# Contiguous 16 KB runs for expert weights, with strided matmul reads, in a two-layer block with mixture of experts

### What does this kernel compute?

```python
def expert_block(args):
    xb, e = args
    return (jax.nn.silu(xb @ w_gate[e]) * (xb @ w_up[e])) @ w_down[e]
# w_gate, w_up: (layers, 32, 1024, 512); w_down: (layers, 32, 512, 1024), float32
```

### What does the change do?

The weights are read from DRAM with another order of the inner channels. Partition p of a gate or up buffer held channels p, 128 + p, 256 + p and so on, eight runs of 512 values; now it holds channels 8p to 8p + 7, one run of 4096 values. Partition p of a down buffer now holds hidden channels 4p to 4p + 3. To match, the transposes of the rows take every eighth channel, and strip j of the gate and up matmuls reads hidden channels j, j + 4, j + 8 and so on, values 16 bytes apart, where it read 128 neighbours. The down matmuls read as before. The norm ahead of the experts keeps six row buffers instead of five.

```diff
-KEPT = 5
+KEPT = 6
...
-        gate_src = ins["moe_w_gate"][layer].rearrange("e (k p) f -> e p k f", p=P)
-        up_src = ins["moe_w_up"][layer].rearrange("e (k p) f -> e p k f", p=P)
-        down_src = ins["moe_w_down"][layer].rearrange("e (k p) d -> e p k d", p=P)
+        gate_src = ins["moe_w_gate"][layer].rearrange("e (p k) f -> e p k f", p=P)
+        up_src = ins["moe_w_up"][layer].rearrange("e (p k) f -> e p k f", p=P)
+        down_src = ins["moe_w_down"][layer].rearrange("e (p k) d -> e p k d", p=P)
...
                     for k in range(KD):
-                        last = pe.transpose(ps[:, X_LOW + k // 4, (k % 4) * n:(k % 4 + 1) * n], xs[0:n, e % 2, k * P:(k + 1) * P], core.c("ident", n)[:, 0:n])
+                        last = pe.transpose(ps[:, X_LOW + k // 4, (k % 4) * n:(k % 4 + 1) * n], xs[0:n, e % 2, :].rearrange("r (c k) -> r k c", k=KD)[:, k, :], core.c("ident", n)[:, 0:n])
...
                             last = pe.matmul(ps[strip(j), bank, cols].rearrange("p (a c) -> p a c", a=2), xT[:, e % 2, k, strip(g)],
-                                             wgu[e % 3][:, :, k, j * FQ:(j + 1) * FQ], start=k == 0, stop=k == KD - 1)
+                                             wgu[e % 3][:, :, k, :].rearrange("p a (f q) -> p q a f", q=QUARTERS)[:, j, :, :], start=k == 0, stop=k == KD - 1)
```

More of the change, by code:

```diff
@@ L717, in moe @@
         room = sb("room", [P, KD * TA])
-        gate_src = ins["moe_w_gate"][layer].rearrange("e (k p) f -> e p k f", p=P)
-        up_src = ins["moe_w_up"][layer].rearrange("e (k p) f -> e p k f", p=P)
-        down_src = ins["moe_w_down"][layer].rearrange("e (k p) d -> e p k d", p=P)
+        gate_src = ins["moe_w_gate"][layer].rearrange("e (p k) f -> e p k f", p=P)
+        up_src = ins["moe_w_up"][layer].rearrange("e (p k) f -> e p k f", p=P)
+        down_src = ins["moe_w_down"][layer].rearrange("e (p k) d -> e p k d", p=P)
         wr = sb("router_w", [P, KD, ROUTER])
         br = sb("router_b", [P, ROUTER])
-        gu_in0, gu_in1, gu_in2, down_in0, down_in1, down_in2, router_in, kept0, kept1, kept2, kept3, kept4 = held.enter_context(
-            signals(nc, "gu_in0 gu_in1 gu_in2 down_in0 down_in1 down_in2 router_in kept0 kept1 kept2 kept3 kept4"))
-        gu_in, down_in, kept = [gu_in0, gu_in1, gu_in2], [down_in0, down_in1, down_in2], [kept0, kept1, kept2, kept3, kept4]
+        gu_in0, gu_in1, gu_in2, down_in0, down_in1, down_in2, router_in, kept0, kept1, kept2, kept3, kept4, kept5 = held.enter_context(
+            signals(nc, "gu_in0 gu_in1 gu_in2 down_in0 down_in1 down_in2 router_in kept0 kept1 kept2 kept3 kept4 kept5"))
+        gu_in, down_in, kept = [gu_in0, gu_in1, gu_in2], [down_in0, down_in1, down_in2], [kept0, kept1, kept2, kept3, kept4, kept5]
         def loads(sp):
@@ L1176, in _ @@
                         for k in range(KD):
-                            last = pe.transpose(ps[:, X, k * ROWS:(k + 1) * ROWS], xb[:, k * P:(k + 1) * P], core.c("ident", ROWS)[:, 0:ROWS])
+                            last = pe.transpose(ps[:, X, k * ROWS:(k + 1) * ROWS], xb[:, :].rearrange("r (c k) -> r k c", k=KD)[:, k, :], core.c("ident", ROWS)[:, 0:ROWS])
                         last.then_inc(x_turned, 1)
@@ L1183, in _ @@
                                 last = pe.matmul(ps[strip(j), GU, 0:2 * FQ].rearrange("p (a c) -> p a c", a=2), xT[:, k, :],
-                                                 wgu[:, :, k, j * FQ:(j + 1) * FQ], start=k == 0, stop=k == KD - 1)
+                                                 wgu[:, :, k, :].rearrange("p a (f q) -> p q a f", q=QUARTERS)[:, j, :, :], start=k == 0, stop=k == KD - 1)
                         last.then_inc(gu_sum, 1)
```

### Where does the old version spend its time?

The page is one execution under the profiler, slowest core; times in us unless marked ns, Lnnn a source line. Parts: engine busy times, 40 slices in busy tenths (PEclk is TensorE's granted clock), DMA queues, the critical chain, the costliest instruction groups (busy, mean ns, idle before and its releaser), DMA issues. The chain is left out here.

```text
span 4053.4 us, 92891 instructions
## 1 busy us (share of the span) xinstructions
PE 3309.0 (82%) x41217; PEld 2039.0 (50%) x41217; DVE 1195.8 (30%) x2883; ACT 776.1 (19%) x1859; POOL 416.6 (10%) x455
## 2 busy tenths in 40 slices
PE   4999997899886399877888777779766749999997
PEld 2445644455444145456666666335433424474574
DVE  2123113411111620045445454542111131062263
ACT  1011001000000211144444443011000010161152
POOL 0000000000000100044334332000000000000000
PEclk7999998899988699879889899789988879999998
DMA  7851113799998612100000001258999943112010
GB/s 272 299 208 42 58 42 125 273 391 381 377 373 296 175 67 77 51 21 11 19 19 19 19 19 52 86 215 299 384 384 386 387 158 119 65 43 69 26 43 26
DMA packets 307450, 646.20 MB, mean 159 GB/s; under 512 B 41229, under 2 KB 82029, under 8 KB 306540
## 3 DMA queue, kind: packets, MB, share of 16 engines
q1 hardware_dynamic: 265796, 575.83, 39.1%
q10 hardware_dynamic: 29848, 33.05, 2.3%
q0 software_dynamic: 11408, 31.37, 2.3%
HBM read 602.69 MB, written 45.23 MB: 160 GB/s over the span
## 5 line engine op out<-in xcount | busy, mean ns | idle before, releaser
L1023 PE MATMUL banks<-w_gate_up,room 128*32 128x256 f32 x8896 | 559.1, 412 | 178.7 <-DMA w_gate_up<-in_moe_w_up_dram 177.4
L1023 PEld LDWEIGHTS banks<-w_gate_up,room 128*32 128x32 f32 x8896 | 327.2, 119 | 395.9 <-issue 248.4
L1041 PE MATMUL banks<-w_down,room 128*32 128x256 f32 x4448 | 255.0, 382 | 12.8 <-issue 8.9
L1109 DVE TENSOR_TENSOR room<-room,banks 128x128 f32<-128x128 f32 x139 | 39.9, 288 | 721.5 <-ACT room L1081 721.5
L390 PE MATMUL banks<-const_cols 128*128 128x512 f32 (+1 forms) x178 | 92.1, 658 | 142.1 <-PEq L46 142.1
L1081 ACT ACTIVATE room<-banks 128x128 f32<-128x128 f32 x139 | 38.6, 278 | 842.3 <-PE banks L1023 842.3
L1041 PEld LDWEIGHTS banks<-w_down,room 128*32 128x32 f32 x4448 | 140.9, 110 | 104.7 <-issue 12.6
L508 PE MATMUL banks<-gmlp_weights,h_turned_gmlp 128*128 128x512 f32 x384 | 175.4, 612 | 13.2 <-DMA gmlp_weights<-in_ga_w_in_dram 13.2
L2268 POOL TENSOR_TENSOR l_quarters<-l_rows,scan_masks 128x256 f32<-128x256 f32 x240 | 147.7, 651 | 248.8 <-ACT l_rows L2182 248.8
L1493 PE MATMUL banks<-mixed,proj_weights 128*128 128x384 f32 x512 | 165.4, 486 | 1.2 <-ACT gate_lora_rest L1428 1.2
L682 PE MATMUL banks<-gmlp_weights,u_channels 128*128 128x512 f32 x384 | 165.1, 592 | 0.8 <-DVE u_channels L648 0.8
(11 more groups left out here) (467 smaller groups left out, 5230.5 us busy)
## 6 DMA issues: line engine op xcount, KB each, us to landing
w_gate_up<-in_moe_w_gate_dram SPq DMA_DIRECT2D x64, 2048.0 KB, 19.3
w_gate_up<-in_moe_w_up_dram SPq DMA_DIRECT2D x64, 2048.0 KB, 24.4
w_down<-in_moe_w_down_dram SPq DMA_DIRECT2D x64, 2048.0 KB, 21.5
u_channels<-in_ada_w_dram SPq DMA_DIRECT2D x40, 1024.0 KB, 7.1
gmlp_weights<-in_ga_w_in_dram SPq DMA_DIRECT2D x8, 2048.0 KB, 8.5
ab_weights<-in_ab_w_in_dram SPq DMA_DIRECT2D x6, 2048.0 KB, 8.6
ada_first<-in_ada_w_dram SPq DMA_DIRECT2D x2, 4096.0 KB, 18.4
gmlp_weights<-in_ga_w_out_dram SPq DMA_DIRECT2D x4, 2048.0 KB, 8.6
```

What stands on the lines that cost most here:

```text
L1023: last = pe.matmul(ps[strip(j), bank, cols].rearrange("p (a c) -> p a c", a=2), xT[:, e % 2, k, strip(g)], wgu[e % 3][:, :, k, j * FQ:(j + ...
L1041: last = pe.matmul(ps[strip(j), Y + g // 2, (g % 2) * DQ:(g % 2 + 1) * DQ], hT[:, g, strip(k)], wd[e % 3][:, k, j * DQ:(j + 1) * DQ], star ...
L1109: dve.tensor_tensor(h[:, g, :], sg[:, g, :], gate_part(g, 1), ALU.mult).then_inc(h_ready, 1)
```

### What were the times without the change?

| | before |
|---|---|
| time, median of 3 (us) | 4042.97 (4035.51 to 4045.79) |
| profiled execution: time, span (us) | 4055.25, 4053.4 |
| TensorE matmul busy | 3309.0 us, 82% |
| VectorE, ScalarE, GpSimd busy | 30%, 19%, 10% |
| DMA | 646.20 MB in 307450 packets, mean 159 GB/s |
| queue q1 (SyncE's loads) | 265796 packets, 575.83 MB |
| gate and up matmuls | 8896 passes, 559.1 us busy, 178.7 us idle before them |
| down matmuls | 4448 passes, 255.0 us busy, 12.8 us idle before them |

### Did it help?

Run time went up by 6.7%.

The kernel became slower: 4310.68 us (median of 4, 4303.49 to 4320.93) against 4043.03 us before, a ratio of 1.0667 (95% interval 1.0638 to 1.0696). The profiled execution has a span of 4314.3 us, 260.9 us more than before.

A forecast was written before the change was run, and what follows sets the result against it. Loading was taken to bound the second expert stage outright and the first in part. Gains of 45 and 45 us, less perhaps 10 us for transposes, gave about -80 us: 3963 us, range 3915 to 4050.

The forecast's parts named there:

- What bounds the stages: Expert stages: loading sets the second's pace outright, the first's in part; TensorE waits 63.5 and 114.0 us for weights.
- that strided reads would be hidden: Gate and up matmuls, every fourth value: a pass takes values at a moderate rate already; nothing in the sum.
- the strongest way to a slower kernel: Gate and up matmuls: strided reads halve TensorE's rate, 302 + 249 us double, about 4410 us; slower 0.22.
- The loading term: Expert stages: longer runs give 430 GB/s, 13% less loading time, or 6.5% if cut at 4 KB; taken 45 and 45 us.
- the 10 us: Row transposes: loading every eighth channel costs TensorE perhaps 10 us in sum.
- The sixth row buffer: Norm ahead of the experts: the sixth buffer counts as nothing.

### Why was the prediction wrong?

The main cause: with the hidden channels in strided quarters, the gate and up matmuls read values 16 bytes apart, and each of their 8896 passes of 256 columns took 115 ns in place of 55 ns at full clock (14.73 against 7.09 us for 128). Their busy time went from 559.1 to 1028.1 us. The strided quarters alone, with gate and up loads in the old 2 KB runs and the transposes as before, made the kernel 1.069 times as long (4335.23 us); the change without them, its down loads in 4 KB runs, made it 0.983 times as long (3991.73 us against 4055.75 us).

**What bounds the stages: right for before, and overturned by the change.** The prediction had loading set the pace, and it did, with TensorE waiting 63.5 and 114.0 us for weights. After the change those waits are gone, TensorE is busy for 98 to 99% of both stages, and SyncE waits 872.9 us, where it waited 66.1 us, for it to free the gate and up buffers. Loading time saved behind that limit is worth nothing there.

**The step that failed: that strided reads would be hidden.** The sum of about -80 us put the strided gate and up reads at nothing. The prediction named the halved matmul rate as the strongest way to a slower kernel and priced it at 4410 us, but gave slower only 0.22, since "a pass takes its values at a moderate rate already", 512 columns in 457 ns of busy time. That rate was no slack. If the four strips run together, a strip takes a value each 4 x 55.4 / 256 = 0.87 ns from neighbouring channels (the 512 columns in 457 ns, a matmul on the whole array, are 0.89 ns a column), 0.91 ns at a stride of two values (7.47 us for 128 passes), and 1.80 ns at a stride of four. Two values in 1.8 ns at a stride of two, one in 1.8 ns at a stride of four: this fits a limit of one 16-byte line of the buffer for each strip every 1.8 ns. Neighbours, four values to a line, stay well inside it, a stride of two just meets it, and a stride of four asks for twice as much. The rates are measured; the line as the mechanism is argued from them, and a stride of three values, which could tell a line from another step, was not run. Turning the strips' order so that no two read the same 2 KB row of the buffer left a pass at 115 ns, so it is not a collision of strips.

The Trainium skill, page "Advanced Engine Details and Errata", section "Memory Cachelines", states that SBUF has 16-byte lines and that at least two hits on a line are needed to absorb the access latency. The runs agree: two float32 values of a line ran at 58 ns a pass, one at 115 ns. The Trainium skill, page "SBUF — State Buffer", section "Door 1: The DMA port swizzle", in its note on cachelines, says that one can stride "4 fp32" for free. Here the measurement decides against it for a matmul's moving reads: a stride of four float32 values doubled the pass.

**The price of the slower outcome: too high by about 100 us.** The 4410 us doubled 551 us of busy time (559.1 us over all passes), part of which had been run below full clock: the granted clock was 0.92 and 0.88 in the stages before, where TensorE kept waiting, and is 1.00 after, where it stands still for 1 to 2% of the time. At full clock the passes were 8896 x 55.4 ns = 493 us, and 1028 us is 2.09 times that. The net was +469 us of busy time less 177 us of waits; the stages grew by 288 us. The rest of the 100 us is the 20 us that the norms gained, told below.

**The loading term: right in kind, about twice too large.** The prediction put the loads' queue at 430 GB/s, from 374, if a 16 KB run stays one packet, and took 45 us off each stage. The runs do stay whole (139264 packets fewer over the program, just what 16 KB packets for the expert weights make). But with gate and up loads in 16 KB runs, down loads in 4 KB runs and the matmuls reading neighbours, the stages became 22.9 and 26.8 us shorter, the cost of the strided transposes included; with a stride of two values and 8 KB down runs, 23.7 and 27.3 us. In 200 us of layer 1 (2900 to 3100 us) the queue brought 77.50 MB, with 4 KB down runs, where it had brought 73.01 MB, 6% more, and layer 1's stage is 5% shorter. While its packets held the DMA engines it moved 407 GB/s, and they held them for 95.1% of the time in place of 97.6%; the other queues' packets had the rest. Even in the stretch after the change with all loads in 16 KB runs it moved 415 GB/s and not 430, in 94.1% of the time. No run shows all loads in 16 KB runs while loading sets the pace of a stage.

**The transposes: a small cost, as reckoned, though the 10 us was a guess.** Their weight loads, now of every eighth channel, take 202 ns in place of 139 ns, and the transposes are busy for 69.4 us in place of 48.9 us. Against the kernel with strided quarters that leaves the transposes and the gate and up runs as before, the stages are 7.7 us longer in sum. That the 10 us lies between 7.7 and 20.5 us is luck.

**The sixth row buffer: right, it is worth nothing.** With it but with gate and up loads in 2 KB runs, the norm blocks took 41.9 and 34.0 us, against 40.9 and 35.9 us before. With five buffers VectorE had no wait for one in layer 0, and layer 1, with four tiles of 128 rows, doesn't use the sixth.

**Not foreseen: 20 us out of the norms.** The norm's block can't end before SyncE has issued six weight loads. Before the change the issues took up to 10.03 us each, and VectorE stood idle for 16.6 us at the end of layer 1's block. With all loads in 16 KB runs an issue takes 0.4 to 1.4 us and the norms became 7.5 and 12.5 us shorter.

### What carries over to other kernels?

A layout that makes DMA runs long may put the stride into the matmul's moving operand: before that trade, measure one pass at that stride, as here 60 ns more in each of 8896 passes outweighed the gain in loading. With float32, two values of each 16 bytes kept the rate and one did not; here a stride of two with gate and up loads in 16 KB runs and down loads in 8 KB runs made the kernel 0.9816 times as long as before, and contiguous quarters with down loads in 4 KB runs 0.9829 times. When a prediction rests on "that cost is hidden", look for a row of the same access at the same rate; if there is none, the chances should say so.

### What did the runs show of the hardware?

The matmul's moving read has a cliff and not a slope: 55, 58 and 115 ns a pass of 256 columns at strides of one, two and four float32 values. The issue of a load on SyncE's queue can be held up by the loads ahead of it. The last three weight loads of 2 MB ahead of layer 1 took 3.67 to 8.26 us to issue behind loads in 2 and 4 KB runs, and 0.56 to 0.75 us when all came in 16 KB runs; a load in 16 KB runs behind two in 2 KB runs still took 7.72 us. An engine that has only to issue can so hold up the end of a block. With larger packets the core's rate in stretches with full DMA engines rose from 385 GB/s to between 408 and 413 GB/s.
